# Griffin mixer: recurrence inputs on VectorE, first quarter's products by pairs of parts, another order of parts near the output panels

**Profiler page.** The page is one execution under the profiler, slowest core; times in us unless marked ns, Lnnn a source line. Parts: engine busy times, 40 slices in busy tenths (PEclk is TensorE's granted clock), DMA queues, the critical chain, the costliest instruction groups (busy, mean ns, idle before and its releaser), DMA issues.

```text
span 1851.1 us, 24555 instructions
## 1 busy us (share of the span) xinstructions
PE 1730.7 (93%) x9392; PEld 1044.9 (56%) x9393; DVE 811.7 (44%) x1136; ACT 608.8 (33%) x791; POOL 52.7 (3%) x82
## 2 busy tenths in 40 slices
PE   8999999889999999998999999999999998999995
PEld 8799997688999898876333333332323332333332
DVE  7854447744544556877232232222223212232224
ACT  6655545443455456643121121111112111111111
POOL 3200001000000210000000000000000000000000
PEclk9999999999999999998999999999999998999998
DMA  9445554502555543347699999999999996999995
GB/s 308 170 149 182 187 195 166 182 1 91 182 182 183 183 142 137 137 157 301 251 410 429 428 429 429 428 429 428 428 429 428 428 398 266 406 428 428 429 429 216
DMA packets 88227, 537.23 MB, mean 290 GB/s; under 512 B 10880, under 2 KB 13032, under 8 KB 63592
## 3 DMA queue, kind: packets, MB, share of 16 engines
q1 hardware_dynamic: 82568, 533.23, 71.6%
q10 hardware_dynamic: 5600, 3.15, 0.6%
HBM read 535.31 MB, written 1.05 MB: 290 GB/s over the span
## 4 chain that ended last, share of the span: by engine, by line
PE 61%; DMA 25%; DVE 9%; ACT 3%; issue 2%; ACTq 1%; SPq 0%; PEldq 0%; DVEq 0%
DMA expert_ring<-in_expert_w_up 25%; PE psA L2137 20%; PE psA L520 13%; PE psB L480 12%; PE psB L503 4%; PE psA L503 2%; DVE w_low L461 2%; PE psB L491 2%; PE psA L2143 1%; PE psB L382 1%; PE psB L2166 1%; PE psB L1524 1%; PE psA L2128 1%; PE psA L1169 1%; PE psA L1170 1%
## 5 line engine op out<-in xcount | busy, mean ns | idle before, releaser
L2137 PE MATMUL psA<-expert_ring,gathered_T 128*64 128x512 f32 x1024 | 455.9, 598 | 30.2 <-DMA expert_ring<-in_expert_w_up 30.2
L2138 PE MATMUL psA<-expert_ring,gathered_T 128*64 128x512 f32 x1024 | 455.9, 598 | 0.0
L461 DVE TENSOR_TENSOR w_low<-panel_ring,w_high 128x1024 fp32r<-128x1024 f32 x244 | 296.2, 1222 | 207.0 <-ACT w_high L454 206.2
L454 ACT ACTIVATE w_high<-panel_ring 128x1024 fp32r<-128x1024 f32 x244 | 254.5, 1055 | 271.8 <-PE psA L520 113.4
L2137 PEld LDWEIGHTS psA<-expert_ring,gathered_T 128*64 128x64 f32 x1024 | 135.3, 137 | 344.4 <-issue 282.9
L2137 PE MATMUL psA<-expert_ring,activated_T 128*64 128x512 f32 x528 | 240.5, 598 | 3.2 <-ACT activated_T L2395 0.9
L2138 PE MATMUL psA<-expert_ring,activated_T 128*64 128x512 f32 x528 | 240.5, 598 | 0.0
L480 PE MATMUL psB<-hT_high,w_high 128*128 128x256 f32 x720 | 204.7, 284 | 4.3 <-DVE w_low L461 4.3
L480 PE MATMUL psB<-hT_high,w_low 128*128 128x256 f32 x720 | 203.7, 283 | 0.0
L480 PE MATMUL psB<-hT_low,w_high 128*128 128x256 f32 x720 | 203.7, 283 | 0.0
L2553 DVE TENSOR_SCALAR normed<-psA 128x512 f32<-128x512 f32 x32 | 22.1, 692 | 390.0 <-PE psA L2138 390.0
(11 more groups left out here) (453 smaller groups left out, 2516.1 us busy)
## 6 DMA issues: line engine op xcount, KB each, us to landing
expert_ring<-in_expert_w_up SPq DMA_DIRECT2D x128, 2048.0 KB, 25.4
expert_ring<-in_expert_w_down SPq DMA_DIRECT2D x64, 2048.0 KB, 22.3
panel_ring<-in_mlp_w SPq DMA_DIRECT2D x32, 2048.0 KB, 7.8
panel_ring<-in_w_in SPq DMA_DIRECT2D x11, 2048.0 KB, 7.9
panel_ring<-in_fox_w_in SPq DMA_DIRECT2D x6, 2048.0 KB, 8.4
panel_ring<-in_lru_w_in SPq DMA_DIRECT2D x3, 2048.0 KB, 13.1
panel_ring<-in_lru_w_out SPq DMA_DIRECT2D x2, 2048.0 KB, 16.4
panel_ring<-in_fox_w_out SPq DMA_DIRECT2D x2, 2048.0 KB, 7.9
```

The lines of the kernel that those rows point to most:

```text
L454: A.activation(part_rows(k.w[n % BUFFERS][0], view), view, ACT.Copy).then_inc(s.w_high, 1)
L461: V.tensor_tensor(w[1], view, w[0].bitcast(F32), ALU.subtract).then_inc(s.w_low, 1)
L2137: M.matmul(ps[0:SLOTS], lhsT, rhs[0], **flags)
L2138: return M.matmul(ps[SLOTS:P], lhsT, rhs[1], **flags)
```

**Old kernel.**

| what | value |
|---|---|
| median of 3 runs | 1850.03 us (1846.71 to 1851.69) |
| the profiled execution's own time | 1852.4 us |
| its span | 1851.1 us |
| PE busy, whole span | 1730.7 us (93%) |
| DVE busy | 811.7 us (44%) |
| ACT busy | 608.8 us (33%) |
| POOL busy | 52.7 us (3%) |
| PE busy from 0 to 98 us | 85.0 us |
| ScalarE's first three high parts | 2.93 us from 11.02 us |
| the chain of waits from 97.04 to 175 us | PE alone, without a gap |

**Computes.**

```python
def rglru_mixer(h, w_in, conv_w, conv_b, w_r, b_r, w_i, b_i, lam, w_out):
    B, S, _ = h.shape                      # 1, 256; width 1024
    u = h @ w_in
    gate_branch, x_branch = jnp.split(u, 2, axis=-1)
    gate_branch = jax.nn.gelu(gate_branch)
    xc = causal_depthwise_conv(x_branch, conv_w, conv_b)
    xb = xc.reshape(B, S, LRU_BLOCKS, LRU_BLOCK_DIM)
    r = jax.nn.sigmoid((jnp.einsum('bsnd,nde->bsne', xb, w_r) + b_r).astype(jnp.float32))
    i = jax.nn.sigmoid((jnp.einsum('bsnd,nde->bsne', xb, w_i) + b_i).astype(jnp.float32))
    ...
    log_a = LRU_C * r * jax.nn.log_sigmoid(lam.astype(jnp.float32))
    a = jnp.exp(log_a)
    mult = jnp.sqrt(-jnp.expm1(2.0 * log_a))
    bt = mult * (i * xc.astype(jnp.float32))
    ...
    _, hs = lax.associative_scan(combine, (a, bt), axis=1)
    y = gate_branch * hs.astype(h.dtype)
    return y @ w_out

def first_block(x, ...):
    for layer in range(DEPTH):             # 2 layers: Griffin, then forgetting attention
        h = rms_norm(x, mix_norm[layer])
        ...
        x = x + mixed
        x = x + sq_relu_mlp(rms_norm(x, mlp_norm[layer]), mlp_w1[layer], mlp_w2[layer])
    return x

def reference(...):
    x = first_block(x, ...)
    return second_block(x, ...)            # hybrid mixer and a layer of 32 experts, top 4
```

**Patch.** Three things. The GpSimd loop that made `(i + 1) * x_conv` in two operations per half goes, and VectorE makes it in one `scalar_tensor_tensor` per half (`inputs`). The products of part 0 go through `first_product_T`: all high*high products first, then high*low, then low*high, each group with its own wait, where `product_T` interleaved them after a wait for both low parts. On ScalarE high part 17 comes ahead of the second half's square root; on VectorE low part 15 comes before `square_gap(1)`, and `scale_gate(1)` and the low parts 18 and 19 are placed anew.

```diff
--- before.py
+++ after.py
@@ -91,7 +91,7 @@
         self.lam = sem("lam_steps")
         self.r_rows, self.padded, self.first_tap = sem("r_rows"), sem("x_padded"), sem("first_tap")
         self.gate_products, self.r_read, self.i_read = sem("gate_products"), sem("r_gate_read"), sem("i_gate_read")
-        self.r_scaled, self.a_done, self.inputs = sem("r_scaled"), sem("a_done"), sem("recurrence_inputs")
+        self.r_scaled, self.a_done = sem("r_scaled"), sem("a_done")
         self.square_gap, self.mult_done = sem("square_gap_ready"), sem("mult_done")
         self.gate_scaled, self.gelu_done, self.gated_h = sem("gate_scaled"), sem("gelu_done"), sem("gated_hidden")
         self.gated_high, self.gated_low = sem("gated_hidden_high"), sem("gated_hidden_low")
@@ -472,6 +472,17 @@
     return k.w[n % BUFFERS]
 
 
+def first_product_T(k, out):
+
+    M, s, h, w = k.nc.tensor, k.s, h_parts(k), [v[:].rearrange("p (k n) -> p k n", n=P) for v in k.w[0]]
+    for (a, b), ready in zip(PARTS, ((s.w_high, 1), (s.h_low, TT), (s.w_low, 1))):
+        M.wait_ge(s.h_high, TT)
+        M.wait_ge(*ready)
+        for c in range(KD):
+            last = M.matmul(out, w[a][:, c, :], h[b][:, c, :], start=(c == 0 and a == b), stop=(c == KD - 1 and a == 1))
+    last.then_inc(s.part_done, 1)
+
+
 def product_T(k, p, i, out):
 
     h, w = h_parts(k), [v[:].rearrange("p (k n) -> p k n", n=P) for v in split_part(k, p, i)]
@@ -652,14 +663,6 @@
     G.wait_ge(*pool.last())
     G.tensor_scalar(c4, c4, 4.0, None, ALU.mult).then_inc(s.lam, 1)
 
-    for j in range(2):
-        h4 = slice(4 * j, 4 * j + 4)
-        G.wait_ge(s.i_read, j + 1)
-        G.wait_ge(s.conv_done, j + 1)
-        G.tensor_scalar(g.ib[:, h4], g.ib[:, h4], 1.0, None, ALU.add).then_inc(*pool.step())
-        G.wait_ge(*pool.last())
-        G.tensor_tensor(g.ib[:, h4], g.ib[:, h4], g.xc[:, h4], ALU.mult).then_inc(s.inputs, 1)
-
 
 def griffin_pe(k, g):
     M, s = k.nc.tensor, k.s
@@ -683,8 +686,7 @@
 
     for _ in range(IDLE_PRODUCTS):
         M.matmul(k.psA[:, 1, 0:2 * P], k.ident[:], k.ident[:].unsqueeze(1).to_broadcast([P, 2, P]), start=True, stop=True)
-    M.wait_ge(s.h_low, 2)
-    product_T(k, p, 0, up(0, 0))
+    first_product_T(k, up(0, 0))
     columns_pe(k)
     product_T(k, p, 1, up(0, 1))
     M.wait_ge(s.r_spread, 2)
@@ -794,8 +796,9 @@
     gelu(0)
     highs(16, 17)
     gated_high(0)
+    highs(17, 18)
     root(1)
-    highs(17, 20)
+    highs(18, 20)
     gelu(1)
     highs(20, 21)
     gated_high(1)
@@ -844,6 +847,12 @@
         V.wait_ge(s.lam, 3)
         V.scalar_tensor_tensor(g.ra[:, h4(j)], g.ra[:, h4(j)], 1.0, c4[:, h4(j)], ALU.add, ALU.mult).then_inc(s.r_scaled, 1)
 
+    def inputs(j):
+
+        V.wait_ge(s.i_read, j + 1)
+        V.wait_ge(s.conv_done, j + 1)
+        V.scalar_tensor_tensor(g.ib[:, h4(j)], g.ib[:, h4(j)], 1.0, g.xc[:, h4(j)], ALU.add, ALU.mult).then_inc(*dve.step())
+
     def square_gap(j):
 
         a2 = g.xpad[:, h4(j), 0:T]
@@ -854,7 +863,7 @@
 
     def scaled_inputs(j):
         V.wait_ge(s.mult_done, j + 1)
-        V.wait_ge(s.inputs, j + 1)
+        V.wait_ge(*dve.last())
         V.scalar_tensor_tensor(g.ib[:, h4(j)], g.ib[:, h4(j)], 0.5, g.th[:, h4(j)], ALU.mult, ALU.mult).then_inc(*dve.step())
 
     def scan(j):
@@ -919,23 +928,24 @@
     taps(3, 3)
     lows(11, 12)
     square_gap(0)
+    inputs(0)
     lows(12, 14)
     scaled_inputs(0)
     scan(0)
     scale_r(1)
     lows(14, 15)
     scale_gate(0)
+    lows(15, 16)
     square_gap(1)
-    lows(15, 16)
     gated(0)
     lows(16, 17)
     gated_low(0)
+    inputs(1)
     lows(17, 18)
+    scale_gate(1)
     scaled_inputs(1)
-    lows(18, 19)
+    lows(18, 20)
     scan(1)
-    scale_gate(1)
-    lows(19, 20)
     gated(1)
     lows(20, 21)
     gated_low(1)
```

**Outcome.** About level: a run takes 0.2% less time than it did.

The changed kernel takes 1845.32 us (median of 20 runs, 1842.77 to 1848.56), the kernel before 1849.62 us (median of 20 runs, 1844.54 to 1851.69): 4.3 us less. The ratio is 0.998 with a 95% interval of 0.9973 to 0.9986, which is 2.6 to 5.0 us. The likeliest time forecast was 1846.7 us, with a range of 1842.0 to 1850.8 us.

A forecast was written before the change was run, and what follows sets the result against it. VectorE's operations up to gated_low were taken to bound the Griffin mixer: 3.9 us given back less 2.3 added, plus 2.03 of waiting, less 0.3, gives 3.3 us saved. Predicted 1846.7 us, range 1842.0 to 1850.8.

The forecast's parts named there:

- VectorE's list up to the second `gated_low`: Griffin mixer, first 100 us: VectorE sets the pace, as TensorE starts the second output panel only at 83.44, after gated_low.
- about 3.9 us given back: VectorE operations at L853, L845 and L851, lengthened beside GpSimd, shorten without its passes: 2.0 + 0.8 + 1.05 us.
- The 2.3 us for the two operations added to VectorE: VectorE's list in the Griffin mixer: two added operations cost about 1.15 us each, leaving a net 1.6 us.
- 0.3 us for new small waits: Griffin mixer: 0.3 us taken off the 3.6 us gain for new small waits, ScalarE staying just ahead.
- just ahead: Griffin mixer, new order: ScalarE stays just ahead, so only 0.3 us is taken off for new small waits.
- the 3.3 us forecast: Whole kernel: 3.3 us saved in the Griffin mixer should reach the end, 0.18% of the time.
- VectorE's 2.03 us of waiting ahead of low part 17: Griffin mixer: ScalarE makes high part 17 before the square root, so VectorE's 2.03 us wait goes as well.
- TensorE's earlier start: First product: TensorE runs about 1.4 us earlier but meets VectorE again later, so this does not add to the sum.
- about 1.3 us of the first 2.73 us of waiting: TensorE ahead of the first product: about 1.3 of 2.73 us idle stay, the high part being there at 12.0.
- The forecast's way to a slower kernel: VectorE's operations not shortened, square root late behind high part 17: list grows 2 to 3 us, 1852.5 us; slower chance 0.03.

**Why the prediction was right, and where its sum was off.**

**What set the end of the stage.** The forecast said that VectorE's list up to the second `gated_low` sets when TensorE goes on, and that what is saved there reaches the end. It does: the start of the second `gated_low`, counted from VectorE's first `hT_low`, came 3.17 us sooner (72.23 to 69.06 us), and so did the update of x behind the second output panel, which ends the Griffin mixer (85.83 to 82.66 us; this distance is called the stage). The profiled spans differ by 4.6 us (1851.1 and 1846.5), the medians by 4.3 us, with an interval of 2.6 to 5.0 us that holds the 3.2 us. Up to the first sum of the expert layer the profiled kernels are 3.0 us apart (882.6 and 879.6 us), as at the end of the Griffin stage. What lies above 3.2 us comes later. No cause is shown for it, and it may be the spread of the runs: with the old order put back into the changed kernel, the same sum starts at 877.8 us, 1.8 us sooner, though the stage is no shorter.

**Main cause: the move of the recurrence inputs from GpSimd to VectorE.** With that move alone the stage took 82.70 us against 85.83 before and 82.66 with the whole change. Each of these is one profiled execution, but all four kernels with the move and without GpSimd's passes agree, at 82.66 to 82.74 us. In the whole time the move alone measured 1.2 us less than the kernel before, from 3.0 less to 0.6 more, so the cause is shown for the stage, and the whole times do not confirm it. It works because two operations on GpSimd cost VectorE more than doing their work itself. With VectorE making the inputs, and GpSimd doing two passes per half beside it for nobody, the stage took 87.12 us, 4.46 more. In that run the VectorE operations that met GpSimd's products took 3.28 and 3.39 us and not 1.2, and each ended 1.09 us after the product did.

The Trainium skill, page "SBUF — State Buffer", section "Who interferes with whom", has a rule for it: a VectorE instruction with two SBUF inputs contends with a GpSimd instruction that reads SBUF. The Trainium skill's same page adds, in its section "Summary: rules for kernel authors", that the one issued second is fully blocked until the first has finished. For GpSimd's products the trace agrees: both VectorE operations started behind a product and ended 1.09 us after it, and both take 1.2 us alone. For GpSimd's additions, which read SBUF as well, it does not: in the kernel before, a low part (a two-input operation) ran in its usual 1.21 us at 45.68, in the middle of the addition of 44.44 to 47.23 us, and two other pieces of VectorE's work beside the additions lost only 0.8 us each. The measurement decides here.

```profile
45.68 1.21 DVE L461 TENSOR_TENSOR w_low<-panel_ring,w_high 128x1024 fp32r<-128x1024 f32 x1
```

```profile
44.44 2.79 POOL L659 TENSOR_SCALAR i_then_b<-i_then_b 128x1024 f32<-128x1024 f32 x1 [10.43 <-ACT i_then_b L737]
```

**Sizes.** The forecast counted what VectorE's operations get back when GpSimd's passes go. Its "about 3.9 us given back" was too small: the pair of convolution taps was lengthened as well, 1.68 us against 0.87 after, so 4.7 us came back. The 2.3 us for the two operations added to VectorE held (2 times 1.14 us). The step that took off 0.3 us for new small waits was too small by 0.9: VectorE now waits 0.34 us for the decay and 0.90 us for high part 15 (ScalarE's rounded copy of the last weight part of the gate branch), so ScalarE does not stay "just ahead" of it everywhere. The sum, with the 2.0 us of the next paragraph, is 4.7 - 2.3 + 2.0 - 1.2 = 3.2 us. It is close to the 3.3 us forecast by luck, because two errors of 0.8 and 0.9 us cancel.

**The order.** The forecast put the end of VectorE's 2.03 us of waiting ahead of low part 17 (its remainder of the second weight part of the first output panel) down to the new order, in which ScalarE makes the high part of it before the square root. That step failed. With the move of the inputs in place and the old order put back, the stage took 82.74 us against 82.66, since the new VectorE operation stands in that gap and leaves 0.89 us of it; the new order trades these for the 0.90 us ahead of low part 15. The order alone, with the inputs on GpSimd and the old first product, brought 1.17 us of stage (84.66 us). So in the stage it is worth something only where the move has not been made, and the two gains do not add. In the whole time the order alone measured 2.5 us less than the kernel before (1.5 to 5.0), more than the move alone; the whole times do not tell the two apart, and one profiled execution of each stands behind the ranking.

**The first product.** That TensorE's earlier start does not add to the sum was right. With the old first product put back the stage took 82.69 us, and TensorE's wait ahead of the first output panel fell from 1.69 to 0.28 us: the time won at the start was spent standing there. The forecast left about 1.3 us of the first 2.73 us of waiting, but by its own rows (the high part is there at 12.0 us, the wait began at 10.92) it comes to 1.1; 1.18 were left.

**The slower side.** The forecast's way to a slower kernel needed VectorE's operations to stay long without GpSimd, and the square root to come late behind high part 17. The operations went back to 1.20 to 1.22 us, and VectorE did not wait for the root.

**What to carry to other kernels.**

Before work is given to GpSimd to relieve VectorE, look in the timeline for VectorE operations that are longer than their twins while GpSimd runs: here 11 us of GpSimd work took 4.7 us from VectorE, and VectorE does the same work in 2.3 us. When two parts of a change remove the same wait, their gains do not add, so take each out alone before crediting it. Here an earlier start of TensorE, which later waits for VectorE, gained nothing and made that wait longer. And with whole times that spread by 4 to 7 us within one kernel, a gain of 3 us has to be followed in the traces of several kernels.

**What the runs showed of the hardware.**

- **A wait can cost more than its length, through the clock.** After waits of 1.41 and 1.69 us at the output panels the granted clock stayed at 1.00. With the inputs on GpSimd, the new order and the new first product, TensorE had been busy without a gap from 52 to 67.5 us, then stood still for 3.02 us, and ran at a granted clock of 0.50 (1.2 of 2.4 GHz) until 76 us. VectorE's second `gated_low` was then done 71.36 us after its first `hT_low`, and the rest of the stage takes 12.4 us at full clock, as in the kernels before and after; that makes 83.7 us, and 85.9 were measured, so the clock took some 2.2 us. With the new order alone TensorE waited 2.45 us; the first five matmuls behind the wait took 0.39 to 0.47 us, the next ones 0.63 us, and about 1 us was lost. With GpSimd's passes kept beside the change it waited 2.43 us, the clock fell to 0.50 from 74 to 76 us, and next to nothing was lost, because TensorE still reached the second output panel (84.67 us) just as VectorE's second `gated_low` was done (84.62). In that run TensorE had also stood still for 2.6 us between 61 and 64 us, and the clock stayed at 1.00 behind that, so the length of a wait alone does not say whether the clock falls. Each of these is one execution.
- **GpSimd's two passes are not alike to VectorE.** The product of two tiles held a VectorE operation for 1.1 to 2.2 us; the addition of a constant, of much the same length (2.8 to 2.9 us), cost 0.8 us where it cost anything, and nothing to the low part in the middle of it. Why is not shown; GpSimd's times are rough in the profile.
- **An operation that reads PSUM was not held.** The kernel before's gate scaling reads PSUM and one SBUF tile; it ran in 1.21 us in the middle of GpSimd's second product:

```profile
60.17 1.21 DVE L867 TENSOR_TENSOR gate<-psB,r_rows 128x1024 f32<-128x1024 f32 x1
```

```profile
59.87 2.65 POOL L661 TENSOR_TENSOR i_then_b<-i_then_b,x_conv 128x1024 f32<-128x1024 f32 x1
```

  The Trainium skill, page "SBUF — State Buffer", section "Who interferes with whom", says that a VectorE instruction with at most one SBUF input, outside the two-port modes, does not contend with GpSimd; this row agrees.
